# Masks of the attention weights in a hybrid decoder layer: set to zero by GpSimd and VectorE after the exponential, in place of matmuls on the scores

## Chip, cores and metric

One Trainium2 chip, eight cores. Each core computes one of the eight batch entries (4096 tokens, width 1024), with no exchange between cores. The metric is device time in microseconds of the slowest core.

## What is computed

One decoder layer: a mixer of attention heads and a gated convolution, then a SwiGLU feed-forward part. Only the attention bears on the change:

```python
for block of 128 queries:
    s = q @ kc.T * scale - slope * dist                    # compressed keys, 255 of them
    p_c = masked_softmax(s, c_end <= tpos);  o_c = p_c @ vc
    imp = p_c.sum(heads of the group) @ overlap            # importance of the 64-token blocks
    idx = top_k(where(valid, imp, -1) or forced, 16)
    s = q @ ks[idx].T * scale - slope * dist               # selected keys
    p_s = masked_softmax(s, dist >= 0);      o_s = p_s @ vs[idx]
    s = q @ kw.T * scale - slope * dist                    # sliding window
    p_w = masked_softmax(s, (dist >= 0) & (dist < 512));  o_w = p_w @ vw
    attn = g0 * o_c + g1 * o_s + g2 * o_w
```

`masked_softmax` gives weight zero where the mask is false. There are 8 query heads in 2 groups.

## The kernel before

It has three parts: projections and convolution (to about 530 us), the mixer (534 to 1448 us), and the feed-forward part. The change touches the mixer alone.

The mixer goes through eight bands `tb` of 512 queries. A *unit* is one branch and one head of a band: C (compressed), W (window) or S (selected). The order of units (`units`, above `plan`) is C of band 0, then for each band its 8 W units, then its 8 S units, with the C unit of the next band behind each S unit. Here "W stage" means the W units of a band and "SC stage" the rest of it.

A unit's scores lie transposed in PSUM, keys on partitions and queries along the columns, in *banks* of 512 columns (`unit_banks`). S has 4*tb full banks and then the diagonal: pieces of 512, 384 + 128 and 256 columns for the four key tiles of the band. W has five full banks: a key tile at the far edge of the window is cut to its first (m+1)*128 queries, one at the diagonal to the queries from m*128 on, so that only one 128 x 128 triangle of each piece needs a mask: the first 128 columns of a diagonal piece, the last 128 of a far piece. `plan` puts banks into *packs* of two (a short bank ends a pack); there are 768 packs, 20 in a W stage of bands 1 to 7.

Scores are made in one of two PSUM slots (`slot`, two banks each), the exponential of a whole pack goes to one of three SBUF buffers `PT`, and the weighted sums go to one of four PSUM banks `sums`. TensorE's program for step p (bottom of its function) is: wait for the exponential of pack p, scores of pack p+2 into the slot that it left, extra work ("fills": B transposes of the block selection, M transposes of the attention output, X the output projection in pieces, T), weighted sums of pack p. In `scores` a mask is one more matmul behind a piece: the identity times a stored triangle (`Ldiag` or `Lfar`, 0 or -30000), added to the 128 columns (L857, L860). The masks of the C units (`Lc`, L847) are of the same kind.

VectorE and Pool (GpSimd) both go through one list, `ten`: units and fills in the order in which their last sums are done. For a W or S unit VectorE takes the reciprocal of the sum column (L994), multiplies by the gate (L996) and scales the 256 output columns (L1000); Pool adds them to the band's output (L1059). For a C unit VectorE does L982 to L991 and Pool adds the importance (L1054, L1057). For B, VectorE writes the selection into the queries' extra rows (L1006); for X it scales (L1023) and Pool adds (L1077). Behind certain items stand further blocks: the search for the 16 best blocks on VectorE (`select`, L963 to L969, four rounds), the squares on Pool (L1066), their reduction on VectorE (L1028), the power -1/2 on Pool (L1084), and the output scale on VectorE (L1031). At the start Pool also multiplies four blocks of the output weights (L1045). Each engine does its program strictly in order.

## Time and profile before

| | us |
|---|---|
| median of 3 runs | 2539.11 (2528.46 to 2546.61) |
| the profiled execution | 2536.93 |
| its span (core 7, the slowest; the others 2506.9 to 2534.1) | 2535.2 |
| TensorE busy / VectorE / ScalarE / Pool | 2224.0 / 1214.4 / 1258.4 / 726.2 |

Busy shares are averages over three parts with different limits. A row of a timeline gives start and length of one instruction; matmul rows overlap, so what one costs is read from the start of the next. Of the mixer, a table of stretches shows stage by stage which engine is full.

### The profile page before, as it was taken

What the parts mean: (1) busy time and instruction counts of PE and PEld (TensorE: products, weight loads), DVE (VectorE), ACT (ScalarE), POOL (GpSimd) and SP (SyncE); (2) the same over time, 40 slices, a digit from 0 to 9 for tenths busy, and PEclk for the clock granted to TensorE, in tenths of its full rate; (3) what the DMA queues carried; (4) which work ended last, traced back from release to release, by engine and by line L of the source; (5) the groups of instructions that cost most, each with busy time, mean ns of one, the idle gap of its engine ahead of it and who ended that gap; (6) DMA issues with size and microseconds to landing.
All of it is one profiled execution on the core that took longest, in us unless ns stands there. A gap on an engine that the chain in (4) does not pass through costs nothing. (4 is left out here: it accounts for less than half of the span.)

```text
span 2535.2 us, 55292 instructions; the slowest of 8 cores (2506.9 to 2535.2 us)
## 1 busy us (share of the span) xinstructions
PE 2224.0 (88%) x18771; PEld 1455.8 (57%) x18771; DVE 1214.4 (48%) x2829; ACT 1258.4 (50%) x1942; POOL 726.2 (29%) x658
## 2 busy tenths in 40 slices
PE   7888889977887888888888789999999999999998
PEld 7444444455555555555555556666666666666665
DVE  0456666447654444434331235555555555555554
ACT  1355444436567888888889712222223223232322
POOL 0533882035543333222222221111111111111111
PEclk9999998868899999999999989999999999999999
DMA  8941425245778221102040252101000000000000
GB/s 228 188 142 57 168 99 125 64 97 98 124 139 141 60 71 49 49 26 71 18 151 18 79 179 101 35 35 34 34 34 27 32 28 35 31 22 33 34 18 34
DMA packets 62780, 190.69 MB, mean 75 GB/s; under 512 B 10384, under 2 KB 34328, under 8 KB 59352
## 3 DMA queue, kind: packets, MB, share of 16 engines
q1 hardware_dynamic: 53168, 138.40, 17.2%
q0 software_dynamic: 9344, 48.77, 10.9%
q8 instruction: 162, 2.65, 0.4%
q14 instruction: 106, 0.87, 0.1%
HBM read 172.99 MB, written 61.60 MB: 93 GB/s over the span
## 5 line engine op out<-in xcount | busy, mean ns | idle before, releaser
L954 ACT ACTIVATE m_PT<-m_slot 128x1024 bf16<-128x1024 f32 (+2 forms) x768 | 722.9, 976 | 189.0 <-PE m_sum L882 53.7
L1287 ACT ACTIVATE f_A<-f_ring,pv 128x256 f32<-128x256 f32 x352 | 166.9, 474 | 760.2 <-PE f_ring L1251 760.2
L851 PE MATMUL m_slot<-m_qS,arena_k 128*128 128x512 bf16 (+3 forms) x1152 | 334.5, 365 | 59.0 <-ACT m_PT L954 45.5
L1332 DVE SCALAR_TENSOR_TENSOR f_t<-f_ring,pv,f_A 128x256 f32<-128x256 f32 x352 | 170.2, 484 | 441.2 <-ACT f_A L1287 441.2
L882 PEld LDWEIGHTS m_sum<-arena_w,m_PT 128*128 128x128 bf16 x5424 | 259.9, 99 | 153.4 <-issue 40.3
L882 PE MATMUL m_sum<-arena_w,m_PT 128*128 128x65 bf16 x5424 | 292.1, 196 | 32.7 <-DVE m_tmp L1000 18.7
L1374 POOL TENSOR_TENSOR mf_x1t<-mf_x1t,mf_tmpo 128x512 f32<-128x512 f32 x44 | 54.4, 1268 | 569.5 <-DVE mf_tmpo L1313 569.4
L1059 POOL TENSOR_TENSOR mf_x1t<-mf_x1t,m_tmp 128x256 f32<-128x256 f32 x128 | 92.7, 724 | 354.1 <-DVE m_tmp L1000 353.7
L1334 DVE SCALAR_TENSOR_TENSOR f_t<-f_ring,pv,f_t 128x256 f32<-128x256 f32 x352 | 170.3, 484 | 37.8 <-DVE f_t L1332 1.4
L418 PE MATMUL p_big<-p_hT,arena_q 128*128 128x512 bf16 x768 | 186.2, 394 | 0.0
L917 PE MATMUL m_sum<-mf_arena_t 128*128 128x512 bf16 x448 | 152.7, 381 | 2.2 <-DVE mf_arena_t L1018 1.1
L1341 DVE TENSOR_TENSOR f_act<-f_ring,f_t 128x256 bf16<-128x256 f32 x352 | 146.0, 415 | 1.5 <-ACT f_t L1290 0.4
L418 PE MATMUL p_big<-p_hT,arena_k 128*128 128x512 bf16 x512 | 128.1, 400 | 19.3 <-DVE p_nst L640 17.9
L1290 ACT ACTIVATE f_t<-f_t 128x256 f32<-128x256 f32 x352 | 143.2, 407 | 1.0 <-DVE f_t L1334 1.0
L851 PEld LDWEIGHTS m_slot<-m_qS,arena_k 128*128 128x128 bf16 x1152 | 83.9, 97 | 97.6 <-issue 79.3
L994 DVE RECIPROCAL m_rw<-m_sum 128x4 f32<-128x4 f32 x128 | 22.9, 179 | 233.7 <-PE m_sum L882 233.3
L1215 PE MATMUL f_down<-mf_arena_t,f_act 128*128 128x512 bf16 x512 | 130.7, 379 | 0.0
L418 PEld LDWEIGHTS p_big<-p_hT,arena_q 128*128 128x128 bf16 x768 | 76.5, 101 | 90.1 <-issue 29.4
L1077 POOL TENSOR_TENSOR mf_arena_t<-mf_arena_t,mf_tmpo 128x512 f32<-128x512 f32 x56 | 70.9, 1267 | 184.0 <-DVE mf_tmpo L1023 183.3
L1023 DVE TENSOR_TENSOR mf_tmpo<-m_sum,g1row 128x512 f32<-128x512 f32 x56 | 38.6, 690 | 158.8 <-PE m_sum L917 158.3
L857 PE MATMUL m_slot<-arena_x,ident_bf 128*128 128x128 bf16 x512 | 103.5, 230 | 3.3 <-issue 3.3
L1374 POOL TENSOR_TENSOR f_x1t<-f_x1t,mf_tmpo 128x512 f32<-128x512 f32 x20 | 24.8, 1269 | 267.8 <-DVE mf_tmpo L1313 267.8
(263 smaller groups left out, 4090.0 us busy)
## 6 DMA issues: line engine op xcount, KB each, us to landing
p_wr<-w_ada POOLq DMA_DIRECT2D x8, 2304.0 KB, 9.9
w_ffn_scratch<-w_ffn POOLq DMA_DIRECT2D x22, 768.0 KB, 15.6
arena_x<-x SPq DMA_DIRECT2D x32, 512.0 KB, 6.6
mf_arena_t<-x SPq DMA_DIRECT2D x32, 512.0 KB, 11.3
out<-mf_arena_t SPq DMA_DIRECT2D x32, 512.0 KB, 2.7
mf_x1t<-out SPq DMA_DIRECT2D x11, 1024.0 KB, 5.7
out<-mf_x1t SPq DMA_DIRECT2D x11, 1024.0 KB, 4.1
p_wr<-w_ada SPq DMA_DIRECT2D x4, 2048.0 KB, 12.2
```

Source lines behind the costliest of these rows:

```text
L418: m = E.matmul(out=out, lhsT=w[:, kc, c0:c0 + 128], rhs=h[:, kc, :], start=(kc == 0), stop=(kc == 7))
L851: m = E.matmul(out=o, lhsT=ksT[:, g, kt * 128:(kt + 1) * 128], rhs=qS[:, h, c0:c1], start=(i == 0), stop=not dg, skip_group_check=True)
L857: m = E.matmul(out=o[:, 0:128], lhsT=ident_bf[:], rhs=Ldiag[:], start=False, stop=True, skip_group_check=True)
L882: m = E.matmul(out=sm[:, s * 128:s * 128 + 65], lhsT=lt, rhs=V[:, kt, 0 if kind == "S" else 1, g, :], start=st_, stop=sp, skip_group_check ...
L917: m = E.matmul(out=o[:], lhsT=lt, rhs=wout[:, kc, hf * 512:(hf + 1) * 512], start=(kc == 0), stop=(kc == 7), skip_group_check=True)
L954: E.activation(out=PT[p % 3][:, 0:n], in_=slot[p % len(SLOTB)][:, 0:n], func=AF.Exp).then_inc(s_exp, 1)
L1215: m = E.matmul(out=down[i][:], lhsT=act[k % NA][:, (i // 2) * 128:(i // 2 + 1) * 128], rhs=wd(c, i % 2), start=(c == 0), stop=(c == NFF - 1))
L1287: E.activation(out=A0[k % 3][:], in_=ring[place["G", fb, c] % 4][:, 0:TBF], func=AF.Identity, scale=fw(0, c)).then_inc(s_A, 1)
L1290: E.activation(out=tt[(k - 1) % 3][:], in_=tt[(k - 1) % 3][:], func=AF.Silu).then_inc(s_silu, 1)
L1332: E.scalar_tensor_tensor(out=tt[k % 3][:], in0=G[:, 1:TBF + 1], scalar=fw(1, c), in1=A0[k % 3][:], op0=ALU.mult, op1=ALU.add).then_inc(s_t ...
L1334: E.scalar_tensor_tensor(out=tt[k % 3][:], in0=G[:, 2:TBF + 2], scalar=fw(2, c), in1=tt[k % 3][:], op0=ALU.mult, op1=ALU.add).then_inc(s_t ...
L1341: E.tensor_tensor(out=act[(k - 1) % NA][:], in0=ring[place["U", fp, cp] % 4][:, 0:TBF], in1=tt[(k - 1) % 3][:], op=ALU.mult).then_inc(s_ac ...
```

## The change

The triangles are no longer added to the scores. After the exponential, Pool sets the upper triangle of a diagonal piece's 128 columns to zero in `PT` (an affine select in place), and VectorE multiplies the 128 columns of a far piece by a stored 0/1 triangle (`Lfar` now holds that; `Ldiag` is gone). `mask_at` places the masks of pack p in VectorE's and Pool's programs ahead of the first item of `ten` whose last sums come in step p or later. TensorE waits for both counts before the weighted sums of a pack that has masks; these sums move from step p to step p+1 behind that step's fills, and `PT` has four buffers in place of three. `plan` counts the units one step later and returns the step of each item in `done`. The C masks stay as they were.

```diff
-    for p in range(len(packs)):
+    for p in range(len(packs) + 1):
         for f, lo, hi in before.get(p, []):
...
             if hi == 8:
                 ten.append(("f", f))
-        for u in sorted({u for u, _ in packs[p]}):
-            if first[u] == p:
+                done.append(p)
+        for u in sorted({u for u, _ in packs[p - 1]}) if p > 0 else []:
+            if first[u] == p - 1:
                 begin(("u", u))
-            if last[u] == p:
+            if last[u] == p - 1:
                 ten.append(("u", u))
+                done.append(p)
...
+            diags, fars, mask_at = [], [], {}
+            for p, pk in enumerate(packs):
+                pieces = [(b * 512 + off, c1 - c0, dg, far) for b, (_, q) in enumerate(pk) for kt, c0, c1, dg, far, off in q]
+                diags.append([o for o, w, dg, far in pieces if dg])
+                fars.append([o + w - 128 for o, w, dg, far in pieces if far])
+                if diags[p] or fars[p]:
+                    mask_at.setdefault(next(t for t, d in enumerate(done) if d >= p), []).append(p)
...
-                                    if dg:
-                                        m = E.matmul(out=o[:, 0:128], lhsT=ident_bf[:], rhs=Ldiag[:], start=False, stop=True, skip_group_check=True)
-                                    if far:
-                                        w = c1 - c0
-                                        m = E.matmul(out=o[:, w - 128:w], lhsT=ident_bf[:], rhs=Lfar[:], start=False, stop=True, skip_group_check=True)
...
                         def weighted(p):
-                            pt = PT[p % 3]
+                            pt = PT[p % 4]
+                            if diags[p]:
+                                E.wait_ge(s_mdiag, sum(len(q) for q in diags[:p + 1]))
+                            if fars[p]:
+                                E.wait_ge(s_mfar, sum(len(q) for q in fars[:p + 1]))
...
-                        for p in range(len(packs)):
-                            E.wait_ge(s_exp, p + 1)
+                        for p in range(len(packs) + 1):
+                            if p < len(packs):
+                                E.wait_ge(s_exp, p + 1)
...
-                            weighted(p)
+                            if p > 0:
+                                weighted(p - 1)
...
                         for t, (w, i) in enumerate(ten):
+                            for p in mask_at.get(t, []):
+                                if fars[p]:
+                                    E.wait_ge(s_exp, p + 1)
+                                for c in fars[p]:
+                                    o = PT[p % 4][:, c:c + 128]
+                                    E.tensor_tensor(out=o, in0=o, in1=Lfar, op=ALU.mult).then_inc(s_mfar, 1)
...
                         for t, (w, i) in enumerate(ten):
+                            for p in mask_at.get(t, []):
+                                if diags[p]:
+                                    E.wait_ge(s_exp, p + 1)
+                                for c in diags[p]:
+                                    o = PT[p % 4][:, c:c + 128]
+                                    E.affine_select(out=o, in_=o, pattern=[[1, 128]], compare_op=ALU.is_ge, fill=0.0, base=0,
+                                                    channel_multiplier=-1).then_inc(s_mdiag, 1)
```

The program order shows where the new instructions stand. First VectorE in the W stage of band 7, before: the last round of the block search that follows unit W1, the output scale of the band before (L1031), and unit W2.

```order
L965 MATCH_REPLACE m_wk<-m_m8,arena_x 128x64 [waits m_dve_step]
L967 MAX m_m8<-m_wk 128x8 [waits m_dve_step]
L969 TENSOR_SCALAR arena_x<-arena_x,m_m8 128x63 [waits m_dve_step]
L1031 TENSOR_TENSOR mf_arena_t<-mf_x1t0,mf_rso 128x4x256 [waits m_rstd]
L994 RECIPROCAL m_rw<-m_sum0 128x4 [waits m_pv]
L996 TENSOR_TENSOR m_rw<-m_rw,arena_w 128x4 [waits m_dve_step]
L1000 TENSOR_TENSOR m_tmp0<-m_sum0,m_rw 128x256 [waits m_dve_step,m_acc_add]
```

The same place after the change, where `m_PT` is the buffer of weights and `arena_x` holds the 0/1 triangle:

```order
L977 TENSOR_SCALAR arena_x<-arena_x,m_m8 128x63 [waits m_dve_step]
L1046 TENSOR_TENSOR mf_arena_t<-mf_x1t0,mf_rso 128x4x256 [waits m_rstd]
L989 TENSOR_TENSOR m_PT2<-m_PT2,arena_x 128x128 [waits m_exp]
L989 TENSOR_TENSOR m_PT2<-m_PT2,arena_x 128x128
L989 TENSOR_TENSOR m_PT3<-m_PT3,arena_x 128x128 [waits m_exp]
L989 TENSOR_TENSOR m_PT3<-m_PT3,arena_x 128x128
L989 TENSOR_TENSOR m_PT0<-m_PT0,arena_x 128x128 [waits m_exp]
L989 TENSOR_TENSOR m_PT0<-m_PT0,arena_x 128x128
L1009 RECIPROCAL m_rw<-m_sum0 128x4 [waits m_pv]
L1011 TENSOR_TENSOR m_rw<-m_rw,arena_w 128x4 [waits m_dve_step]
L1015 TENSOR_TENSOR m_tmp0<-m_sum0,m_rw 128x256 [waits m_dve_step,m_acc_add]
```

Six far masks, of packs 626, 627 and 628, stand between the output scale and unit W2, behind the whole search.

Pool at the start of the same W stage, before: the add of the last S unit, the squares, the importance of the last C unit, the add of W0, and the two steps of the power -1/2.

```order
L1059 TENSOR_TENSOR mf_x1t<-mf_x1t,m_tmp 128x4x64 [waits m_sum_read]
L1066 TENSOR_TENSOR mf_sqo<-mf_x1t 128x1024 [waits m_acc_add,m_square_sum]
L1057 TENSOR_TENSOR arena_x<-m_U,arena_x 128x4x63 [waits m_sum_read,m_imp_add]
L1059 TENSOR_TENSOR mf_x1t<-mf_x1t,m_tmp 128x4x64 [waits m_sum_read]
L1082 TENSOR_SCALAR mf_rso<-mf_ssq 128x16 [waits m_square_sum,m_out]
L1084 TENSOR_TENSOR mf_rso<-mf_rso,mhalf 128x16 [waits m_pool_step]
```

And after it:

```order
L1088 TENSOR_TENSOR mf_sqo<-mf_x1t0 128x1024 [waits m_acc_add,m_square_sum]
L1062 AFFINE_SELECT m_PT0<-m_PT0 128x128 [waits m_exp]
L1079 TENSOR_TENSOR arena_x<-m_U1,arena_x 128x4x63 [waits m_sum_read,m_imp_add]
L1062 AFFINE_SELECT m_PT1<-m_PT1 128x128 [waits m_exp]
L1062 AFFINE_SELECT m_PT1<-m_PT1 128x128
L1062 AFFINE_SELECT m_PT2<-m_PT2 128x128 [waits m_exp]
L1062 AFFINE_SELECT m_PT3<-m_PT3 128x128 [waits m_exp]
L1081 TENSOR_TENSOR mf_x1t1<-mf_x1t1,m_tmp0 128x4x64 [waits m_sum_read]
L1104 TENSOR_SCALAR mf_rso<-mf_ssq 128x16 [waits m_square_sum,m_out]
L1106 TENSOR_TENSOR mf_rso<-mf_rso,mhalf 128x16 [waits m_pool_step]
L1062 AFFINE_SELECT m_PT0<-m_PT0 128x128 [waits m_exp]
L1062 AFFINE_SELECT m_PT0<-m_PT0 128x128 x2
```

The mask of pack 620 stands behind the squares, those of 621 to 623 between the last C unit's add and the add of W0, and the three of pack 624 behind the power.

TensorE in the same stage, after the change: scores of one pack without masks between them, and weighted sums that wait for both counts.

```order
L861 MATMUL m_slot1<-m_qA1,arena_q 128x384 [waits m_exp]
L861 MATMUL m_slot1<-m_qA1,arena_q 128x128
L861 MATMUL m_slot1<-m_qA1,arena_q 128x256 x2
L888 MATMUL m_sum0<-arena_w,m_PT2 128x65 [waits m_diag_masked,m_far_masked]
L888 MATMUL m_sum0<-arena_w,m_PT2 128x65 x7
L861 MATMUL m_slot0<-m_qA1,arena_q 128x512 [waits m_exp,m_qA1_in]
```

Before, a mask matmul (L857, L860) followed each piece, and the weighted sums of a pack waited only for its exponential.

## Rows read from the trace of the kernel before

**Rows 1.** Stretches of the mixer: us, then busy us of each engine

```profile
core 7: us, PE busy (x) PEld busy (x) DVE busy (x) ACT busy (x) POOL busy (x), PEclk, DMA share, GB/s
541.30:568.60 27.30, 16.57 (x146) 11.43 (x143) 21.63 (x82) 10.81 (x16) 18.46 (x15) 0.56 0.37 68
...
626.10:678.20 52.10, 43.18 (x436) 25.70 (x433) 35.70 (x90) 30.71 (x33) 27.36 (x31) 0.93 0.74 108
...
1290.40:1313.70 23.30, 20.54 (x298) 16.02 (x299) 18.55 (x52) 20.10 (x21) 10.72 (x11) 1.00 0.71 208
1313.70:1448.00 134.30, 114.45 (x1368) 69.90 (x1365) 21.83 (x47) 122.02 (x132) 28.27 (x25) 1.00 0.21 68
```

**Rows 2.** Waits of TensorE in the mixer: us in total, times, longest

```profile
PE m_sum L882 <- DVE m_tmp L1000: 18.7, 5, 7.0
```

**Rows 3.** Groups by line: the two kinds of mask matmul

```profile
L857 PE MATMUL m_slot<-arena_x,ident_bf 128*128 128x128 bf16 x512 | 103.5, 230 | 3.3 <-issue 3.3
...
L860 PE MATMUL m_slot<-arena_x,ident_bf 128*128 128x128 bf16 x224 | 44.8, 226 | 0.5 <-issue 0.5
```

**Rows 4.** Timeline of TensorE and ScalarE, two packs of the window stage of band 7

```profile
1295.36 1.94 ACT L954 ACTIVATE m_PT<-m_slot 128x1024 bf16<-128x1024 f32 x2 [0.39 <-PE m_sum L882]
...
1296.63 0.32 PE L854 MATMUL m_slot<-m_qA,arena_q 68*128 68x384 bf16 x1 [0.35 <-ACT m_PT L954]
...
1296.79 0.22 PE L860 MATMUL m_slot<-arena_x,ident_bf 128*128 128x128 bf16 x1
...
1296.85 0.22 PE L854 MATMUL m_slot<-m_qA,arena_q 68*128 68x128 bf16 x1
...
1297.31 0.40 PE L882 MATMUL m_sum<-arena_w,m_PT 128*128 128x65 bf16 x8
...
1297.55 0.27 PE L854 MATMUL m_slot<-m_qA,arena_q 68*128 68x256 bf16 x1
```

**Rows 5.** Timeline of VectorE in the same stage

```profile
1290.30 0.18 DVE L994 RECIPROCAL m_rw<-m_sum 128x4 f32<-128x4 f32 x1 [12.75 <-PE m_sum L882]
...
1292.70 1.64 DVE L986 TENSOR_TENSOR m_rw<-m_rw,arena_w 128x4 f32<-128x4 f32 x1
...
1296.42 1.21 DVE L1028 TENSOR_REDUCE mf_ssq<-mf_sqo 128x16 f32<-128x1024 f32 x1
...
1298.44 0.42 DVE L1000 TENSOR_TENSOR m_tmp<-m_sum,m_rw 128x256 f32<-128x256 f32 x1 [0.17 <-DVE m_rw L996]
1298.78 0.22 DVE L963 MAX8 m_m<-arena_x 128x8 f32<-128x64 f32 x1
...
1301.05 0.81 DVE L969 TENSOR_SCALAR arena_x<-arena_x,m_m 128x63 bf16<-128x63 f32 x1
...
1304.04 0.26 DVE L969 TENSOR_SCALAR arena_x<-arena_x,m_m 128x63 bf16<-128x63 f32 x1
1304.20 1.22 DVE L1031 TENSOR_TENSOR mf_arena_t<-mf_x1t,mf_rso 128x1024 bf16<-128x1024 f32 x1
...
1307.90 2.29 DVE L1006 TENSOR_TENSOR m_qS<-m_sum,arena_x 64x2048 bf16<-64x2048 bf16 x1
...
1314.67 0.18 DVE L994 RECIPROCAL m_rw<-m_sum 128x4 f32<-128x4 f32 x1 [0.35 <-PE m_sum L882]
```

**Rows 6.** Timeline of Pool in the same stage

```profile
1291.49 0.73 POOL L1059 TENSOR_TENSOR mf_x1t<-mf_x1t,m_tmp 128x256 f32<-128x256 f32 x1 [13.07 <-DVE m_tmp L1000]
1292.42 1.89 POOL L1066 TENSOR_TENSOR mf_sqo<-mf_x1t 128x1024 f32<-128x1024 f32 x1 [0.20 <-POOL mf_x1t L1059]
...
1298.20 2.91 POOL L1084 TENSOR_TENSOR mf_rso<-mf_rso,mhalf 128x16 f32<-128x16 f32 x1
```

**Rows 7.** Groups of Pool by line: output weights, and one affine select

```profile
L1045 POOL TENSOR_SCALAR mf_arena_t<-mf_arena_t,pv 128x1024 bf16<-128x1024 f32 x4 | 11.3, 2835 | 0.0
...
L722 POOL TENSOR_SCALAR_AFFINE_SELECT arena_x<-arena_x 128x128 bf16<-128x128 bf16 x1 | 0.3, 292 | 0.0
```

**Rows 8.** Groups of ScalarE in the window stage of band 7

```profile
L954 ACT ACTIVATE m_PT<-m_slot 128x1024 bf16<-128x1024 f32 x21 | 21.0, 1023 | 4.0 <-PE m_sum L882 3.0 <-PE m_slot L857 0.3 <-PE m_slot L860 0.2
```

More of the change, by code:

```diff
@@ L132, in plan @@
             before.setdefault(points[-1] if parts == 1 else points[q], []).append((f, lo, hi))
-    ten, held, place, prev = [], [], {}, {}
+    ten, done, held, place, prev = [], [], [], {}, {}
     def begin(key):
@@ L145, in plan @@
                 ten.append(("f", f))
-        for u in sorted({u for u, _ in packs[p]}):
-            if first[u] == p:
+                done.append(p)
+        for u in sorted({u for u, _ in packs[p - 1]}) if p > 0 else []:
+            if first[u] == p - 1:
                 begin(("u", u))
-            if last[u] == p:
+            if last[u] == p - 1:
                 ten.append(("u", u))
+                done.append(p)
     prev = {k: -1 if v is None else ten.index(v) for k, v in prev.items()}
-    return us, packs, first, last, fills, before, ten, prev, place
+    return us, packs, first, last, fills, before, ten, done, prev, place
 def build_program():
@@ L714, in _ @@
                         E.memset(ap=Lc, constant=0.0)
[L715 to L716 removed]
+                        E.memset(ap=Lfar, constant=1.0).then_inc(*kp.up())
                         for g in range(2):
@@ L721, in _ @@
                         E.wait_ge(s_pool, kp.n)
-                        E.affine_select(out=Ldiag, in_=Ldiag, pattern=[[1, 128]], compare_op=ALU.is_ge, fill=NEG, base=0,
-                                        channel_multiplier=-1)
-                        E.affine_select(out=Lfar, in_=Lfar, pattern=[[-1, 128]], compare_op=ALU.is_ge, fill=NEG, base=-1,
+                        E.affine_select(out=Lfar, in_=Lfar, pattern=[[-1, 128]], compare_op=ALU.is_ge, fill=0.0, base=-1,
                                         channel_multiplier=1)
@@ L739, in _ @@
                         E.wait_ge(s_gates, 8)
-            us, packs, first, last, fills, before, ten, prev, place = plan()
+            us, packs, first, last, fills, before, ten, done, prev, place = plan()
             at = {k: i for i, k in enumerate(us)}
@@ L807, in build_program @@
                 qS = sb("qS", [128, 8, TB], BF16)
-                PT = [sb(f"PT{i}", [128, 512 * max(SLOTB)], BF16) for i in range(3)]
+                PT = [sb(f"PT{i}", [128, 512 * max(SLOTB)], BF16) for i in range(4)]
                 U = [sb(f"U{i}", [128, 4, 63]) for i in range(2)]
@@ L819, in build_program @@
                 s_score, s_exp, s_pv, s_fill, s_rel = [sem("m_" + n) for n in ("score", "exp", "pv", "fill", "sum_read")]
-                s_imp, s_selb = sem("m_imp_add"), sem("m_selb")
+                s_imp, s_selb, s_mdiag, s_mfar = [sem("m_" + n) for n in ("imp_add", "selb", "diag_masked", "far_masked")]
                 s_dve, s_pool = sem("m_dve_step"), sem("m_pool_step")
@@ L851, in scores @@
                                         m = E.matmul(out=o, lhsT=ksT[:, g, kt * 128:(kt + 1) * 128], rhs=qS[:, h, c0:c1], start=(i == 0),
-                                                     stop=not dg, skip_group_check=True)
+                                                     stop=True, skip_group_check=True)
                                     else:
                                         m = E.matmul(out=o, lhsT=kwT[0:68, g, kt * 128:(kt + 1) * 128], rhs=qA[tb % 2][0:68, h, c0:c1], start=(i == 0),
-                                                     stop=not (dg or far), skip_group_check=True)
-                                    if dg:
-                                        m = E.matmul(out=o[:, 0:128], lhsT=ident_bf[:], rhs=Ldiag[:], start=False, stop=True, skip_group_check=True)
-                                    if far:
-                                        w = c1 - c0
-                                        m = E.matmul(out=o[:, w - 128:w], lhsT=ident_bf[:], rhs=Lfar[:], start=False, stop=True, skip_group_check=True)
+                                                     stop=True, skip_group_check=True)
                             m.then_inc(s_score, 1)
                         def weighted(p):
-                            pt = PT[p % 3]
+                            pt = PT[p % 4]
[3 more added lines that the diff above has]
+                                E.wait_ge(s_mfar, sum(len(q) for q in fars[:p + 1]))
                             for b, (un, pieces) in enumerate(packs[p]):
@@ L951, in _ @@
                             E.wait_ge(s_score, p + 1)
-                            if p >= 3:
-                                E.wait_ge(s_pv, pack_banks[p - 3])
-                            E.activation(out=PT[p % 3][:, 0:n], in_=slot[p % len(SLOTB)][:, 0:n], func=AF.Exp).then_inc(s_exp, 1)
+                            if p >= 4:
+                                E.wait_ge(s_pv, pack_banks[p - 4])
+                            E.activation(out=PT[p % 4][:, 0:n], in_=slot[p % len(SLOTB)][:, 0:n], func=AF.Exp).then_inc(s_exp, 1)
                     @block.vector
```

5 lines of the change are left out of this document (2 added, 3 removed).

## The prediction

> **What bounds the kernel now.** I read the stretches first, because an average over the span hides the stages [rows 1]. The change lives between 534 and 1448 us: eight bands of 512 queries, each a W stage (window scores of 8 heads) and an SC stage (selected scores, with the next band's compressed scores between them). In the window stage of band 7 (1290.4 to 1313.7) TensorE is busy 20.5 of 23.3 us, ScalarE 20.1, VectorE 18.6 and Pool 10.7: 20 packs at 1.165 us. In the last SC stage it is TensorE 114.5 and ScalarE 122.0 of 134.3. So two engines feed each other: an exponential, then the scores that reuse its PSUM slot.
>
> The timeline shows that loop [rows 4]. Two exponentials take 1.94 us, so 0.97 each; the first ends at about 1296.33, TensorE starts the next scores at 1296.63 (0.30 later), spends 0.68 on four pieces and four masks and 0.24 on eight weighted sums (1297.31 to 1297.55). One mask matmul holds its place for 0.06 us (1296.79 to 1296.85), although its row says 0.22: the rows overlap. The waits of TensorE then show what it does not wait for [rows 2]: VectorE's reads of the sums cost it 18.7 us in 5 places of 914 us. VectorE and Pool may lag by up to four units (the four sum banks), and they do: in band 7 VectorE is in one block of other work from 1298.78 to 1305.4 [rows 5], and TensorE goes on.
>
> **The change, part by part.** *Removed:* 512 + 224 mask matmuls [rows 3]; 736 x 0.056 us is 41 us of TensorE at full clock, 64 of them (3.6 us) in each of the seven W stages that have a far edge, 32 (1.8 us) in each SC stage, 32 in the window stage of band 0. In the loop above a pack's masks (0.18) stand between one exponential and the next in the same slot, so where nothing else interferes the pack of 1.165 us falls towards ScalarE's 0.92 (a pair of 1.94 minus one of 1.02 [rows 8]).
>
> *Added on Pool:* 512 affine selects of 128 x 128 in bf16. The trace has that shape and operation at 0.292 us [rows 7]; 32 per stage are 9.3 us, which with the 10.7 of [rows 1] is 20 of 23.3. *Added on VectorE:* 224 multiplies 128 x 128, a form that it does not show; the bounds are 0.18 (a reciprocal of 128 x 4) and 0.42 (a 128 x 256 product), and I take 0.25, nearer the small one as bf16 moves half the bytes: 32 per stage are 8 us, with 18.6 now 26.6 of 23.3. On this sum alone VectorE no longer fits.
>
> *Added wait:* the weighted sums of pack p now need both masks of that pack. Moved one pack later, they are due about 1.7 us after the previous weighted sums end (one whole step and the next scores). Behind the waiting matmul in TensorE's queue stand the scores three packs ahead, so ScalarE runs dry after at most two packs. And the masks stand in queues that are served in order, behind the unit work of the pack before. That is the whole matter. I walked the window stage of band 7, with the order after the change and the durations of [rows 4 to 8]; hand-overs between engines are 0.14 (1291.35 to 1291.49).
>
> - *Squares.* The last SC unit ends, VectorE's chain takes 1.05 us (1290.30 to 1291.35), Pool adds 0.73 and squares 1.89 until 1294.31 [rows 6]; the first diagonal mask (pack 620) comes behind: 4.6 after the unit's end, due at 1.8: 2.8 late. VectorE's small product that needs SBUF twice sat 1.64 us until the squares ended [rows 5], so the compressed unit's add and the masks of pack 621 behind it are another 1.2 late.
> - *Power.* After unit W0: chain 1.05, reduction 1.21, Pool 0.2 and 2.91 for the power, three masks 0.88, hand-overs: weighted sums of pack 624 are 5.0 late.
> - *Selection.* After unit W1 VectorE does the eight-largest search and the output scale: chain 1.05, 1298.78 to 1304.20 (5.4; I take 4.9, as one step of the kind that takes 0.26 at best stood 0.81 there, behind a Pool add), 1.22, two multiplies: pack 626 is 6.8 late.
> - *The transposed selection* (2.29 on VectorE), then a unit chain and Pool's 0.73 add and two masks: pack 631 is 2.6 late.
> - *Four plain units:* chain 1.05, add 0.73, two or three masks 0.6 to 0.9, hand-overs 0.4 make 2.8 to 3.0 after the unit, against 1.7: late by 0.9, 1.1, 1.1 and 1.6, in all 4.7.
>
> Together 23.1 us of stalls (rounded parts; 22.95 unrounded). Between them TensorE catches up, so the rest runs at about ScalarE's pace, 18.2 for 20 packs. The walk ends at 41.1 us after the unit's end, where the trace needs 24.4 (1290.30 to 1314.67): **+16.8 us**. Seven such stages: **+117**. Bands 1 to 3 have weight-cast issues on Pool between their masks, and window stages that are longer already; I set the one against the other.
>
> *Window stage of band 0* (27.3 us, 3.4 a unit): Pool has four products of 2.83 us [rows 7], two ahead of the first mask and two between it and the next, 11.3 us that no sum waited for until now. Then each of 8 units needs chain 1.05, add 0.73, four masks 1.17, hand-overs 0.4 and scores and sums at the low clock of that stretch, some 0.9: 4.2 against 3.4, 6.4 in eight. **+18** (bounds 6, if the products hide, and 28, if each unit's stall is twice that).
>
> *SC stages.* In late bands the masks stand in the last two packs of a unit, ten or more packs behind the last other item, and I count no stall: the three masks of the last full pack leave TensorE 0.17 earlier, of which I count 0.13 for 40 units: **-5**. In band 1 a unit has four packs (6.5 us of 52.1) and its masks come behind a projection add, a unit add and a compressed add on Pool: about 1.5 us late, 8 times: **+12**; band 0 about 1 us per unit: **+8**; band 2 half a microsecond: **+4**.
>
> *Clock.* In the window stage of band 0, with TensorE busy 16.6 of 27.3 us (and that at slow rows), the granted clock is 0.56, between the levels 1.2 and 2.4 GHz; in band 7 it is 1.00 [rows 1]. The walk leaves TensorE at work for 14 of 41 us, so part of each window stage will run at the low level. Stalls cover most of it; I count **+10**, between 0 and 40 (the matmul time of all seven stages doubled, 14 us more in each, some 60% of it beside a stall).
>
> *Nothing:* the fourth weight buffer adds no wait (scores of pack p already follow the weighted sums of p-4 on TensorE); SyncE issues the same DMAs in the same order, and its loads for the next band, one pack later, have 20 packs of cover; the one more step at the end is under 1 us.
>
> **Sum.** 117 + 18 + 12 + 8 + 4 - 5 + 10 = 164 us on the profiled execution's 2536.9, which is 2 us below the median 2539.1: 2701 us.
>
> A row and a rule: VectorE's product of 128 x 4 took 1.64 us beside Pool's squares and ended with them [rows 5, 6]. The Trainium skill ("SBUF — State Buffer", section "Who interferes with whom") says that a VectorE instruction with two SBUF inputs and a GpSimd instruction that reads SBUF hold one port against each other for the whole instruction; the trace agrees here. By that rule every far mask can wait for an affine select and the reverse, which makes the sum larger; this is the third rival below.
>
> **Rivals.**
> 1. *The pack of slack is enough* (faster). If masks arrive within 1.7 us of the previous sums, only the removal is left: W stages at 0.97 us per pack, 3.9 us less in seven, 5 in the late SC stages, some 5 in bands 0 to 2: 2500 us. For it: Pool is idle over half of the window stage. Against: it is idle while it waits for VectorE, in the same queue. It decides if no other item of more than 0.6 us stands ahead of a mask. 0.06.
> 2. *Only the three long items stall* (squares, power, selection), each about 1 us shorter than walked, and plain units fit: 14.6 - 3.0 = 11.6 of stalls on packs of 0.97 is 31.0 us, 6.6 more than the 24.4; 7 x 6.6 + 18 + 10 = 74 gives 2611 us. 0.18.
> 3. *Port and clock on top.* Each of 32 multiplies waits for a select (0.29), 5 to 9 us per W stage, and the clock is low for most of it, 7 more: 14 x 7 = 98 above the forecast: 2800 us. 0.20.
> 4. *No net effect:* gains of 41 us against stalls of the same size, between the cases 1 and 2: 2540 us. 0.03.
> The forecast has 0.53.
>
> **How the numbers follow.** A measurement here tells about 1% from no change. Faster by over 1% is rival 1, 0.06; within 1% 0.03; slower 0.91. The range leaves out rival 1 and the outer half of rivals 2 and 3: 2600 to 2800 us.
>
> **What would show it.** In the changed profile the window stages take 35 to 48 us instead of 23 or a little more; TensorE waits at the weighted sums for Pool's affine selects and VectorE's multiplies, over 100 us in all, the longest near 5 to 7 us behind the power and the selection; ScalarE's idle time before the exponentials grows by as much; the feed-forward part from 1448 us on keeps its length; the late SC stages are a little shorter; the granted clock dips in the window stages. I am wrong if these stages stay at 23 to 26 us (then the hand-over chains are shorter than walked), or if TensorE's new waits are there and the time does not move.

## The result and the profile after

The changed kernel takes 2730.0 and 2732.1 us; the ratio to the kernel before is 1.0765 (95% interval 1.0696 to 1.0834). Two of its four executions fell in the chip's slower state, and all comparisons here leave such executions out. The profiled execution took 2732.07 us, with a span of 2730.5 on core 6, the slowest. Against 2536.93 and 2535.2 before, that is 195 us more; 164 were forecast.

I read the stretches of the mixer first, as in [rows 1]. Columns: us, then busy us and count of TensorE, its weight loads, VectorE, ScalarE, Pool, then granted clock, DMA share, GB/s. The rows are the window stages of bands 0, 1 and 2, the SC stage of band 6, and both stages of band 7 of the changed kernel:

```profile
532.40:573.30 40.90, 17.59 (x129) 9.27 (x127) 23.82 (x95) 11.17 (x17) 27.97 (x47) 0.54 0.26 55
...
610.90:654.90 44.00, 28.40 (x237) 17.90 (x237) 23.89 (x88) 20.48 (x20) 21.74 (x48) 0.50 0.62 142
...
714.00:759.10 45.10, 28.33 (x239) 18.18 (x241) 23.31 (x82) 20.48 (x22) 21.55 (x49) 0.51 0.74 167
...
1326.00:1461.10 135.10, 110.20 (x1226) 66.72 (x1245) 30.26 (x95) 112.56 (x120) 35.30 (x62) 0.95 0.04 17
1461.10:1504.30 43.20, 25.34 (x228) 16.61 (x230) 23.21 (x81) 20.29 (x21) 17.87 (x40) 0.59 0.35 117
1504.30:1640.70 136.40, 110.48 (x1314) 68.81 (x1335) 21.30 (x49) 121.56 (x132) 36.33 (x57) 0.99 0.17 65
```

The window stage of band 7 went from 23.3 to 43.2 us. No engine is full in it: TensorE has 64 mask matmuls less than before and is busy longer (25.3 us against 20.5), because its granted clock fell from 1.00 to 0.59, so that it spent most of the stage at the lower of its two levels. The waits of TensorE in the mixer (us in total, times, longest) name what it waits for, where [rows 2] had 18.7:

```profile
PE m_sum L888 <- POOL m_PT L1062: 126.3, 78, 7.9
PE m_sum L888 <- DVE m_PT L989: 53.6, 13, 5.8
...
PE m_sum L888 <- DVE m_tmp L1015: 36.3, 9, 7.0
```

That is 180 us for the masks and another 36 for something that the prediction did not have: VectorE's reads of the sums.

ScalarE's timeline in the window stage of band 7 shows the stalls of the walk one by one, as idle time before an exponential:

```profile
1460.22 5.07 ACT L962 ACTIVATE m_PT<-m_slot 128x1024 bf16<-128x1024 f32 x5 [1.05 <-PE m_sum L888]
1468.85 2.04 ACT L962 ACTIVATE m_PT<-m_slot 128x1024 bf16<-128x1024 f32 x2 [3.56 <-PE m_sum L888]
...
1478.30 1.02 ACT L962 ACTIVATE m_PT<-m_slot 128x1024 bf16<-128x1024 f32 x1 [4.70 <-PE m_slot L861]
1479.60 1.02 ACT L962 ACTIVATE m_PT<-m_slot 128x1024 bf16<-128x1024 f32 x1 [0.27 <-PE m_slot L861]
1486.47 1.02 ACT L962 ACTIVATE m_PT<-m_slot 128x1024 bf16<-128x1024 f32 x1 [5.85 <-PE m_slot L861]
...
1491.16 1.02 ACT L962 ACTIVATE m_PT<-m_slot 128x1024 bf16<-128x1024 f32 x1 [1.08 <-PE m_slot L861]
...
1496.04 1.02 ACT L962 ACTIVATE m_PT<-m_slot 128x1024 bf16<-128x1024 f32 x1 [2.56 <-PE m_slot L861]
```

3.56 stands behind the squares, 4.70 behind the power, 5.85 behind the block search; with 0.69 and 2.02 further on they make 20.5 us. Between the stalls a pack takes 1.29 (1478.30 to 1479.60), at the low clock. TensorE's timeline names what ended each of the four longest: the first and the third a multiply of VectorE, the second and the fourth a select of Pool.

```profile
1466.97 0.60 PE L888 MATMUL m_sum<-arena_w,m_PT 128*128 128x65 bf16 x8 [2.86 <-DVE m_PT L989]
1476.70 0.60 PE L888 MATMUL m_sum<-arena_w,m_PT 128*128 128x65 bf16 x8 [4.27 <-POOL m_PT L1062]
1484.87 0.60 PE L888 MATMUL m_sum<-arena_w,m_PT 128*128 128x65 bf16 x8 [5.42 <-DVE m_PT L989]
...
1494.43 0.60 PE L888 MATMUL m_sum<-arena_w,m_PT 128*128 128x65 bf16 x8 [2.13 <-POOL m_PT L1062]
```

VectorE's multiplies of the third stall start at 1484.37, right behind the block search and the output scale; the one that ended the first stood beside Pool's squares (both rows are shown further down). In Pool's timeline the selects stand right behind the long item, the squares or the power, or behind the add of a unit that VectorE finished late:

```profile
1464.39 1.89 POOL L1088 TENSOR_TENSOR mf_sqo<-mf_x1t 128x1024 f32<-128x1024 f32 x1 [0.20 <-POOL mf_x1t L1081]
1466.24 0.29 POOL L1062 TENSOR_SCALAR_AFFINE_SELECT m_PT<-m_PT 128x128 bf16<-128x128 bf16 x1
...
1472.79 2.91 POOL L1106 TENSOR_TENSOR mf_rso<-mf_rso,mhalf 128x16 f32<-128x16 f32 x1
1475.66 1.03 POOL L1062 TENSOR_SCALAR_AFFINE_SELECT m_PT<-m_PT 128x128 bf16<-128x128 bf16 x4
...
1487.84 0.72 POOL L1081 TENSOR_TENSOR mf_x1t<-mf_x1t,m_tmp 128x256 f32<-128x256 f32 x1 [7.53 <-DVE m_tmp L1015]
1488.52 1.03 POOL L1062 TENSOR_SCALAR_AFFINE_SELECT m_PT<-m_PT 128x128 bf16<-128x128 bf16 x4
```

Of the 36 us, 34.5 are in the SC stages of bands 1 to 6. VectorE's timeline in the SC stage of band 6, where before it read the sums of unit S4 *ahead* of the block search:

```profile
1407.29 0.69 DVE L1038 TENSOR_TENSOR mf_tmpo<-m_sum,g1row 128x512 f32<-128x512 f32 x1 [6.04 <-PE m_sum L923]
1407.90 0.22 DVE L971 MAX8 m_m<-arena_x 128x8 f32<-128x64 f32 x1
...
1413.08 1.22 DVE L1046 TENSOR_TENSOR mf_arena_t<-mf_x1t,mf_rso 128x1024 bf16<-128x1024 f32 x1
1414.21 0.18 DVE L1009 RECIPROCAL m_rw<-m_sum 128x4 f32<-128x4 f32 x1
1414.49 0.17 DVE L1011 TENSOR_TENSOR m_rw<-m_rw,arena_w 128x4 f32<-128x4 f32 x1
1414.83 0.42 DVE L1015 TENSOR_TENSOR m_tmp<-m_sum,m_rw 128x256 f32<-128x256 f32 x1 [0.17 <-DVE m_rw L1011]
```

and TensorE and ScalarE at the same place:

```profile
1415.40 0.60 PE L888 MATMUL m_sum<-arena_w,m_PT 128*128 128x65 bf16 x8 [6.37 <-DVE m_tmp L1015]
...
1417.01 1.02 ACT L962 ACTIVATE m_PT<-m_slot 128x1024 bf16<-128x1024 f32 x1 [7.13 <-PE m_slot L858]
```

Because the sums come one step later, the list `ten` now has a projection piece (X 5 of the band before) ahead of unit S4: both are done in the same step, and fills go first. The search and the output scale hang on a position in that list, so they slid ahead of S4. Unit S5's sums need S4's bank: TensorE stands for 6.37 us, ScalarE for 7.13, once in each of the bands 2 to 6.

The table adds up the stages on the slowest core of each profile, each stage counted from the start of its first exponential to that of the next stage (so window stage 0 is 29.1 us, where the stretch of [rows 1] ends earlier). The first two rows are before and after; the others are the experiments below.

| | time (profiled) | W0 | W1-3 | W4-7 | SC0-1 | SC2-6 | SC7 |
|---|---|---|---|---|---|---|---|
| before | 2536.9 | 29.1 | 83.2 | 93.0 | 81.9 | 485.2 | 134.3 |
| after | 2732.1 | 40.8 | 132.5 | 173.3 | 96.7 | 528.5 | 136.4 |
| e1 | 2580.9 | 31.6 | 87.1 | 97.1 | 80.0 | 518.7 | 136.5 |
| e2 | 2547.4 | 31.2 | 88.6 | 98.3 | 78.8 | 492.2 | 136.5 |
| e3 | 2584.2 | 31.4 | 87.1 | 97.4 | 75.0 | 534.3 | 135.2 |
| e10 | 2604.7 | 32.8 | 106.2 | 119.8 | 73.5 | 509.1 | 135.3 |
| e11 | 2540.1 | 31.2 | 86.2 | 96.3 | 72.4 | 488.9 | 135.3 |
| e4 | 2699.1 | 40.8 | 131.7 | 173.2 | 98.5 | 494.4 | 136.3 |
| e5 | 2684.8 | 40.9 | 124.3 | 158.5 | 97.9 | 496.2 | 135.8 |
| e6 | 2594.9 | 31.5 | 112.1 | 143.2 | 72.0 | 472.5 | 136.4 |
| e8 | 2604.2 | 39.0 | 109.9 | 128.5 | 83.5 | 481.1 | 133.7 |
| e9 | 2683.8 | 40.0 | 129.3 | 166.4 | 96.0 | 489.7 | 136.4 |
| e12 | 2599.4 | 37.2 | 98.4 | 133.0 | 76.8 | 499.1 | 135.5 |
| e13 | 2568.0 | 33.0 | 100.5 | 122.3 | 67.6 | 483.6 | 134.3 |

So the loss is 129.6 us in the seven later window stages, 11.7 in window stage 0, 14.8 in SC0-1, 43.3 in SC2-6 and 2.1 in SC7, 201.5 in all; the mixer began 8.9 us earlier (541.3 to 532.4), and 2.5 us come behind it.

### The profile page after: what moved, and what is told of

The parts are those of the page before. It is cut to its first block and busy times, and to the rows that moved or that the text cites. A ratio compares the mean times of both kernels' runs of the same rounds, so it can differ in the third digit from the quotient of the medians.

```text
span 2730.5 us, 55124 instructions; the slowest of 8 cores (2716.9 to 2730.5 us)
## 1 busy us (share of the span) xinstructions
PE 2237.6 (82%) x17753; PEld 1444.6 (53%) x18035; DVE 1221.3 (45%) x3053; ACT 1261.0 (46%) x1942; POOL 855.0 (31%) x1168
## 5 line engine op out<-in xcount | busy, mean ns | idle before, releaser
L888 PE MATMUL m_sum<-arena_w,m_PT 128*128 128x65 bf16 x5424 | 322.1, 206 | 219.2 <-POOL m_PT L1062 126.9
L888 PEld LDWEIGHTS m_sum<-arena_w,m_PT 128*128 128x128 bf16 x5424 | 286.9, 106 | 399.9 <-issue 302.3
L858 PE MATMUL m_slot<-m_qS,arena_k 128*128 128x512 bf16 (+3 forms) x1056 | 320.2, 379 | 58.1 <-ACT m_PT L962 36.9
L420 PE MATMUL p_big<-p_hT,arena_q 128*128 128x512 bf16 x756 | 176.1, 380 | 0.8
L1062 POOL TENSOR_SCALAR_AFFINE_SELECT m_PT<-m_PT 128x128 bf16<-128x128 bf16 x512 | 133.2, 293 | 115.2 <-ACT m_PT L962 114.9
L420 PE MATMUL p_big<-p_hT,arena_k 128*128 128x512 bf16 x493 | 120.4, 388 | 22.9 <-DVE p_nst L642 20.2
L1237 PE MATMUL f_down<-mf_arena_t,f_act 128*128 128x512 bf16 x465 | 121.0, 379 | 2.5
```

The lines of the kernel that those rows point to most:

```text
L420: m = E.matmul(out=out, lhsT=w[:, kc, c0:c0 + 128], rhs=h[:, kc, :], start=(kc == 0), stop=(kc == 7))
L858: m = E.matmul(out=o, lhsT=ksT[:, g, kt * 128:(kt + 1) * 128], rhs=qS[:, h, c0:c1], start=(i == 0), stop=True, skip_group_check=True)
L888: m = E.matmul(out=sm[:, s * 128:s * 128 + 65], lhsT=lt, rhs=V[:, kt, 0 if kind == "S" else 1, g, :], start=st_, stop=sp, skip_group_check ...
L1237: m = E.matmul(out=down[i][:], lhsT=act[k % NA][:, (i // 2) * 128:(i // 2 + 1) * 128], rhs=wd(c, i % 2), start=(c == 0), stop=(c == NFF - 1))
```

## The experiments

Theory A: the window stages lose because the masks come late through two in-order queues, the selected stages because the search slid ahead of S4's read. Rivals: B, the selected stages lose by their own masks; C, the later sums cost by themselves; D, the work costs (Pool and VectorE too full, or in each other's way at a port), not the wait.

**The later sums alone, and the order of the search.** e1 (e1_later_only) has the sums one pack later and four buffers, with all triangles as matmuls. e2 (e2_later_reordered) is e1 with the search behind S4 again.

```diff
# e2, behind the loop that fills later_sel and later_out
+            for late in (later_sel, later_out):
+                for t in sorted(late):
+                    if ten[t][0] == "f" and ten[t + 1][0] == "u" and done[t + 1] == done[t]:
+                        late.setdefault(t + 1, []).extend(late.pop(t))
```

> Sums one pack later and four weight buffers, but all triangles still as matmuls on the scores. Theory A (the window stages lose because the masks stand late in the two in-order queues; the selected stages lose about 7 us each in bands 2 to 6 because the later sums put a projection item, and with it the block search, ahead of the read of unit S4): window stages within 2 us of before, SC stages of bands 2 to 6 6 to 9 us longer, in all 2575 us (2560 to 2590), TensorE waiting some 35 us for VectorE's scaled sums. Rival B (the selected stages lose because of their own masks): 2537 us (2527 to 2547), SC stages as before. Rival C (one more step between exponential and sums costs the window stages by itself): over 2620.

> As the run before it, but the block search and the output scale are put behind unit S4 where the later sums had put them ahead of it. Theory A: the loss of the selected stages goes, 2537 us (2527 to 2550), within 3 us of before in every stage. If the swap is not the cause: as the run before it.

Measured: e1 1.0182 of before (1.0122 to 1.0242; 2581 and 2597 us, the second above its range), e2 1.0023 (1.0001 to 1.0046). In its time e2 is as expected, but not in every stage: window stage 1 is 9 us longer than before and SC0 8 shorter, and its SC2 holds a wait of 20.2 us for a load, of which more at e3. In e1 the waits for VectorE's reads are back without any mask:

```profile
PE m_sum L898 <- DVE m_tmp L1025: 55.7, 15, 7.2
```

e2 has 16.5 there. So theory A holds for most of the loss of the SC stages, and C falls: the swapped order is worth some 33 us, and moving the sums a pack later costs next to nothing once the order is put back. What the selected stages lose by their own masks (B) these two runs, whose triangles are matmuls, do not show; e4 does.

**The whole change with the search put back.** e4 (e4_full_reordered) is the changed kernel with the four lines of e2.

> The whole change, with the block search and the output scale put behind unit S4 as in e2_later_reordered. Theory A: the swap and the late masks are two separate losses, so the SC stages of bands 2 to 6 come back to 0 to 4 us over before and the window stages keep their 43 to 45 us: 2692 us (2675 to 2708). If the late masks alone make the selected stages longer: as the changed kernel, 2730.

Measured: 1.0671 (1.0629 to 1.0713), 2699 and 2707 us. The SC stages 2 to 6 go from 528.5 to 494.4, the window stages stay as they were (173.2). The two losses are separate: 33 us of the time for the swap, the rest for the masks.

Part of that rest is in the SC stages too, so rival B is not empty. In SC2 to SC6 TensorE still waits 9.2, 5.7, 7.6, 4.4 and 0.6 us for Pool's selects, 27.5 in all. In band 2, for one, four selects stand behind the power (Pool and TensorE of e4):

```profile
802.83 2.93 POOL L1110 TENSOR_TENSOR mf_rso<-mf_rso,mhalf 128x16 f32<-128x16 f32 x1
805.73 1.02 POOL L1066 TENSOR_SCALAR_AFFINE_SELECT m_PT<-m_PT 128x128 bf16<-128x128 bf16 x4
...
806.16 0.60 PE L892 MATMUL m_sum<-arena_w,m_PT 128*128 128x65 bf16 x8 [4.27 <-POOL m_PT L1066]
```

e6 below, the same order with the diagonals as matmuls, takes 472.5 us in these stages. So the 43.3 us are 34.1 for the swap (528.5 - 494.4) and 21.9 for the diagonal masks on Pool (494.4 - 472.5), less 12.7 by which the stages are shorter than before when neither is there (485.2 - 472.5).

**No masks, and masks that nobody waits for.** e3 (e3_no_masks) leaves the triangles out; e10 (e10_masks_unused) does every select and multiply in its place, on spare areas, and TensorE waits for none.

```diff
# e10, in weighted(), on VectorE and on Pool; each also waits for the one before it
-                            if diags[p]:
-                                E.wait_ge(s_mdiag, sum(len(q) for q in diags[:p + 1]))
-                            if fars[p]:
-                                E.wait_ge(s_mfar, sum(len(q) for q in fars[:p + 1]))
...
-                                    o = PT[p % 4][:, c:c + 128]
+                                    o = Lfar
...
-                                    o = PT[p % 4][:, c:c + 128]
-                                    E.affine_select(out=o, in_=o, pattern=[[1, 128]], compare_op=ALU.is_ge, fill=0.0, base=0,
+                                    o = spare
+                                    E.affine_select(out=o, in_=ident_bf[:], pattern=[[1, 128]], compare_op=ALU.is_ge, fill=0.0, base=0,
```

> The changed kernel with the triangles of window and selected units left out altogether (so the weights of those 128 x 128 triangles stay as they are), neither matmuls nor masks nor waits. Theory A: window stages of 20 to 22 us in the late bands, SC stages of bands 2 to 6 still 5 to 8 us longer than before from the swap: 2540 us (2520 to 2555). Rival C (the later sums cost by themselves): window stages over 30 us, over 2620.

> The changed kernel with all 512 affine selects and 224 multiplies in their places, waiting for the same exponentials, but on spare 128 x 128 areas, and the weighted sums wait for none of them (so the triangles stay unmasked). Theory A (the wait through the queues costs, not the work): window stages within 4 us of the run without masks, 2560 us (2535 to 2590). Rival D (the work itself: Pool and VectorE too full, or in each other's way at one port): window stages of 32 us or more, over 2640 us. Between the two, the part over the run without masks is the price of the work, and the part under the changed kernel that of the wait.

Measured: e3 1.0159 (1.0122 to 1.0196), e10 1.0228 (1.0195 to 1.0261). e3 missed on both sides of its reasoning. Its window stages stayed at 24.4 us in place of 20 to 22. And its slowest core, like five others, waits in band 2 for a load, 24.1 us in one place:

```profile
PE m_sum L925 <- DMA mf_arena_t<-mixc_scratch: 27.0, 2, 24.1
```

On this core the load landed 49.7 us after its issue, where on the slowest core before it took 20.5 and held up nothing; why it took longer is not shown. The slowest cores of e2, e11, e12 and e13 wait for it too (20.2, 21.2, 18.2 and 11.4 us, all in SC2), that of e1 for 5.0; those of the changed kernel, e4, e5, e6, e8, e9 and e10 do not. So times near that of the kernel before are compared by their stages.

e10 came out 10 us above its range: its window stages are 29.9 us in the late bands, 5.6 over e3, not within 4. Over all window stages the work costs 42.9 us more than no masks (258.8 to 215.9). But the changed kernel, with the same work and the wait, has 346.6 there, and 127 us more in all. Theory D's "over 2640" is refuted: in the window stages the wait is 87.8 us (346.6 to 258.8), about two thirds, and the work at most a third. (e10's selects also wait for each other, four in 1.55 us in place of 1.03, and for their exponentials in the queue, so 42.9 is if anything too much.)

**What the removal can gain.** e11 (e11_no_masks_reordered) is e3 with the four lines of e2.

> As e3_no_masks (window and selected triangles left out altogether), with the block search and the output scale behind unit S4: the most that any way of masking off TensorE could gain. If the removed matmuls were worth the 41 us of the estimate: 2500 us. From e3_no_masks, where the window stages did not get shorter: 2545 us (2515 to 2560), so no gain over before.

Measured: 1.0046 (1.0017 to 1.0076). With 736 matmuls gone and nothing in their place the kernel is no faster than before. In part that is the load of band 2:

```profile
PE m_sum L929 <- DMA mf_arena_t<-mixc_scratch: 21.2, 1, 21.2
```

On cores 2 and 5, where TensorE waits for it neither in e2 nor in e11, the mixer from its first window exponential on takes 898.5 and 898.4 us in e2 and 889.5 and 885.4 in e11. So leaving the matmuls out is worth 9 to 13 us there, not 41, most of it in the SC stages. Why the window stage does not shrink: its stretch (columns as above), ScalarE and TensorE in band 7:

```profile
1289.60:1313.00 23.40, 18.15 (x229) 12.75 (x230) 15.64 (x50) 19.82 (x22) 10.67 (x11) 0.94 0.63 208
```

```profile
1300.18 8.12 ACT L968 ACTIVATE m_PT<-m_slot 128x1024 bf16<-128x1024 f32 x8 [0.17 <-PE m_sum L894]
...
1308.86 0.61 PE L918 MATMUL m_sum<-ident_bf,mf_arena_t 128*128 128x128 bf16 x8 [1.75 <-DVE m_tmp L1021]
...
1310.30 2.02 ACT L968 ACTIVATE m_PT<-m_slot 128x1024 bf16<-128x1024 f32 x2 [2.01 <-PE m_sum L894]
```

The row of eight hides a rhythm. One by one they read:

```profile
1301.10 1.02 ACT L968 ACTIVATE m_PT<-m_slot 128x1024 bf16<-128x1024 f32 x1
...
1302.20 1.02 ACT L968 ACTIVATE m_PT<-m_slot 128x1024 bf16<-128x1024 f32 x1
...
1303.12 1.02 ACT L968 ACTIVATE m_PT<-m_slot 128x1024 bf16<-128x1024 f32 x1
```

The starts lie 1.10 and 0.92 apart, over the row 1.01 on average (8 in 8.12), and not 0.92 throughout: between the first two ScalarE stands idle for 0.08. What the packs gain that way goes again where TensorE reaches a transpose whose bank VectorE has not yet read, as VectorE is no faster (1.75, and 2.01 on ScalarE), and the granted clock is 0.94. The stage takes 23.4 us, against 23.7 in e2 with all its matmuls.

**One engine at a time.** e5 (e5_diag_pool_only) masks the diagonals on Pool and keeps the far triangles as matmuls, e6 (e6_far_dve_only) the other way round; both have the search put back. `post_diag` and `post_far` say which kind is masked after the exponential.

```diff
# e5; e6 has diag and far exchanged
-                pieces = [(b * 512 + off, c1 - c0, dg, far) for b, (_, q) in enumerate(pk) for kt, c0, c1, dg, far, off in q]
+                pieces = [(b * 512 + off, c1 - c0, dg and post_diag(un), far and post_far(un)) for b, (un, q) in enumerate(pk) for kt, c0, c1, dg, far, off in q]
...
+                                    if far and not post_far(un):
+                                        w = c1 - c0
+                                        m = E.matmul(out=o[:, w - 128:w], lhsT=ident_bf[:], rhs=Lfar[:], start=False, stop=True, skip_group_check=True)
```

> As e4_full_reordered, but only the diagonal triangles are set to zero (Pool), the far ones are matmuls again. Theory A (each mask waits for the items ahead of it in its own queue): the stall behind the search (6.8 us) goes, those behind the squares, the power and the unit adds stay, so window stages of 34 to 38 us in the late bands, 2640 us (2610 to 2665). Theory D (Pool and VectorE hold each other up when both mask): window stages under 30 us, below 2600.

> As e4_full_reordered, but only the far triangles are set to zero (VectorE), the diagonal ones are matmuls again. Theory A: the stall behind the search (6.8 us) and about 2 us behind the transposed selection stay, nothing waits for Pool: window stages of 31 to 35 us in the late bands, SC stages as before, 2610 us (2580 to 2640). Theory D: below 2580, and the losses of this run and of the one before add up to less than half of that of both together; by theory A they add up to the whole or a little more.

Measured: e5 1.0593 (1.0566 to 1.0619), 2679 to 2688 us and so above its range, window stages of 39.6 us in the late bands; e6 1.0250 (1.0226 to 1.0273), 2595 to 2597, in its range, window stages of 35.8 and so a little above the 31 to 35. Over e2 they lose 137 and 48 us, together 185 against the 152 of e4 (in the window stages alone 105.6 and 68.7 against 127.5): the two overlap, Pool's side alone already makes most of the loss, and theory D, by which they would add up to less than half, is out. What e5's forecast had wrong is that the search holds up Pool too. VectorE, Pool and ScalarE in e5 at that place, in order of time:

```profile
1440.76 1.22 DVE L1060 TENSOR_TENSOR mf_arena_t<-mf_x1t,mf_rso 128x1024 bf16<-128x1024 f32 x1
1441.89 0.17 DVE L1023 RECIPROCAL m_rw<-m_sum 128x4 f32<-128x4 f32 x1
...
1443.08 0.72 POOL L1095 TENSOR_TENSOR mf_x1t<-mf_x1t,m_tmp 128x256 f32<-128x256 f32 x1 [5.25 <-DVE m_tmp L1029]
1443.75 1.02 POOL L1076 TENSOR_SCALAR_AFFINE_SELECT m_PT<-m_PT 128x128 bf16<-128x128 bf16 x4
...
1446.50 1.02 ACT L976 ACTIVATE m_PT<-m_slot 128x1024 bf16<-128x1024 f32 x1 [3.26 <-PE m_slot L876]
```

Pool idles 5.25 us in front of the add of unit W2, whose data VectorE has only after the search; the selects behind that add wait with it. So with two in-order queues that feed each other, the block on one was here a block on both.

**Slack, place, and both.** e8 (e8_two_packs_later) has the sums two packs later (a fifth buffer); e9 (e9_search_in_four) the search's four rounds behind four successive items; e12 (e12_masks_first) every mask two packs earlier in its queue; e13 (e13_all_three) all three. All have the search put back.

```diff
# e8
-                            if p > 0:
-                                weighted(p - 1)
+                            if p >= 2:
+                                weighted(p - 2)
...
# e9
-                            for tb, g in later_sel.get(t, []):
-                                select(tb, g)
+                            for d in range(4):
+                                for tb, g in later_sel.get(t - d, []):
+                                    select(tb, g, d)
...
# e12
-                    mask_at.setdefault(next(t for t, d in enumerate(done) if d >= p), []).append(p)
+                    mask_at.setdefault(next(t for t, d in enumerate(done) if d >= p - 2), []).append(p)
```

> As e4_full_reordered, with the weighted sums two packs later in place of one and a fifth buffer of weights; all masks where they were in the two queues. Theory A (late masks against one pack of slack): each stall of the walk becomes shorter by one pack, 1.1 us, and the four plain units nearly fit, so 8 to 10 us off each window stage: 33 to 36 us, in all 2630 us (2600 to 2660). Theory D (the engines' load or their port): as e4_full_reordered, 2700.

> As e4_full_reordered, with the four rounds of the block search spread behind four successive items in place of one block: the same instructions, only their place on VectorE changes. Theory A: the stall of 6.8 us behind the search becomes about 3, and the three items after it lose about 1 us of what that gains: 2 us off each window stage, 2685 us (2665 to 2700). Theory D: no change, 2700.

> As e4_full_reordered, with every mask two packs earlier in its queue, that is ahead of the items whose last sums come up to two steps before; same work, same slack. Theory A: the stalls of the walk become shorter by two packs each (2.2 us), the plain units fit: window stages of 29 to 33 us, 2605 us (2575 to 2645). Theory D: 2700.

> The three together: sums two packs later, masks two packs earlier in the queues, the search in four rounds. Theory A: only the power on Pool (2.9 us) is still longer than the slack, so the window stages come to about those of the run with unused masks (30 us) or less and the time to 2550 to 2590 us, which is still not under the kernel before, since the run without any masks was not.

Measured: e8 1.0259 (1.0211 to 1.0308), e9 1.0577 (1.0539 to 1.0616), e12 1.0251 (1.0208 to 1.0294), e13 1.0122 (1.0085 to 1.0160); each in its range of the time, e8 at its lower end with window stages shorter than the 33 to 36 expected, e12 with window stages just above its 29 to 33. Late window stages, mean of four: 43.3 in e4, then 41.6 (e9), 33.2 (e12), 32.1 (e8), 30.6 (e13). The instructions of the masks are the same in all five; only their place and their slack differ, and in e9 and e13 the place of the search, and that moves 131 us. TensorE's waits for masks at the weighted sums were 189 us in e4 (139.0 and 50.4); in e13 they are 48, most of it in these two rows, of which the second is the fifth buffer:

```profile
PE m_sum L892 <- POOL m_PT L1068: 21.3, 16, 4.2
PE m_sum L892 <- POOL arena_x L1068: 19.2, 7, 6.4
```

No version beat the kernel before, and by e11 this kind had about 10 us of the mixer to gain at most.

## Why the forecast held, and the term that did not

*The mechanism* was as forecast: masks late in two queues that are served in order, behind items that nobody waited for until then. e10 against the changed kernel, and e8, e9 and e12 each by itself, show it.

*The walk of the window stage* gave +16.8 in band 7, measured +19.8; seven stages +117, measured +129.6. The stalls were sized right (2.8 and 1.2, 5.0, 6.8, 2.6, 4.7 forecast, 23.1 in all; 20.5 measured). What was short is the rest: 18.2 us for 20 packs, at ScalarE's pace, where 22.7 are left (43.2 - 20.5), since exponentials in a row start 1.01 apart on average, not 0.92, and the packs between stalls 1.29 and more at a granted clock of 0.59. This 4.5 is what the clock and the pace cost in a stage, and 2.6 of it came back in shorter stalls; the +10 for the clock was to stand for that. (The last 1.1 of the difference is the base: the walk was held against 24.4 us, the stage against 23.3.)

*Window stage 0:* +18 forecast, +11.7 measured; e6, with no mask on Pool, has 2.4 there, so it is Pool's queue, as forecast. TensorE waits 20.1 us for selects in that stage, 13.5 of them in the two places behind the four products; that the stage grew by less is because 8.1 us of waits for VectorE's reads before are 2.2 after. *SC0 and SC1:* +20 forecast, +14.8 measured over before, and 19.7 from e2 to e4, as the later sums by themselves shorten SC0; e6 has none of it (72.0), so this too is Pool.

*The step that failed* is "In late bands the masks stand in the last two packs of a unit ... and I count no stall: -5". Measured is +43.3 in SC2 to SC6 (with band 2, for which +4 was counted) and +2.1 in SC7. Two things went wrong in it. The larger is 34.1 us: the prediction looked for late masks only, and not at what else "one step later" does to the list `ten`: a projection piece changes places with a unit, and a block of 6.3 us slides in front of a read of the sums (1407.90 to 1414.21). The other is the masks: they do stand clear in bands 6 and 7 (0.6 and 0.9 us of waits in SC6 and SC7 of e4), but in bands 2 to 5 the power, an add or a late read still stands ahead of them, 26.9 us of waits where none was counted beyond the +4. [rows 2] had the clue: the kernel before already paid 18.7 us in five places for just such reads.

*The removal* was credited with a pack at 0.92 us in the walk: e11 has 1.01 in its best row, and of 41 us of matmuls 9 to 13 show on cores that do not wait for the load, none in the time, where the rival "the pack of slack is enough" would have had 2500 us. That rival is out on both counts. *Port and clock on top* was right that both are there and wrong on their size: it had 14 us a window stage above the forecast, and the late stages came out 3 above; the work costs 5.6 us a late window stage in e10. *Only the three long items stall* (2611) is out: the items behind the search stall too (1.08, 2.56, 0.69, 2.02). That the total came within 31 us of the forecast is in part luck: the mixer's own loss is 201.5 us, and the 8.9 us by which it began earlier were no part of the forecast.

A row and a rule once more. Six multiplies take 0.89 us when Pool is idle. Behind the squares the first alone takes 1.11, and another 0.72 (VectorE's timeline, band 7):

```profile
1465.25 1.11 DVE L989 TENSOR_TENSOR m_PT<-m_PT,arena_x 128x128 bf16<-128x128 bf16 x1
...
1466.53 0.72 DVE L989 TENSOR_TENSOR m_PT<-m_PT,arena_x 128x128 bf16<-128x128 bf16 x1
...
1484.37 0.89 DVE L989 TENSOR_TENSOR m_PT<-m_PT,arena_x 128x128 bf16<-128x128 bf16 x6
```

The first starts at 1465.25 and ends with Pool's squares (1464.39 and 1.89). The Trainium skill ("SBUF — State Buffer", section "Who interferes with whom") states that a VectorE instruction with two SBUF inputs and a GpSimd instruction that reads SBUF contend for one port; this trace agrees. While nobody waits for the masks all that their work adds, this included, is 5.6 us a late stage (e10). In the changed kernel TensorE's first stall ends with such a multiply; how much of it is the port's no run separates.

## What to carry to other kernels

Work moved off a busy engine to a half-idle one is worth only what the path gains, and first measure that by leaving the work out: here it was nothing in the time, and some 10 of 41 us on cores where TensorE waited for no load. A half-idle engine that serves a queue in order is not free on demand: what counts is the longest item ahead of the new work against the slack of whoever waits, and a wait on one of two engines that feed each other is a wait on both. When a step is moved by one place in a planner's list, compare the order of everything that is attached to positions in that list, also where the moved work itself has room.

## What the runs showed of the hardware

- The granted clock in the window stage of band 7, between its two levels (0.5 is 1.2 GHz, 1.00 is 2.4), was 1.00 before (a stage of 23.3 us) and in e2 (23.7), 0.94 in e11 (23.4), 0.79 in e10 (30.1), 0.65 in e13 (30.5), 0.57 in e8 (32.1) and 0.59 after (43.2): lower wherever TensorE stood for stalls of some us, but not in the order of the stage's length.
- An affine select of 128 x 128 in bf16 took 293 ns on average, 512 times, and 0.25 us from start to start in a row; VectorE's product of the same shape took a median of 218 ns, 0.14 us from start to start while Pool was idle, and at most 1573 ns.
- An exponential of 128 x 1024 takes 1.02 us by its row, and a second one behind it can start 0.92 us after the first (1302.20 and 1303.12 in e11).
